# Products without use in the last five steps of a chunked recurrence on TensorE

## The edit

Two functions are added and called in the places where `logits` and `kk_means` would stand. `logit_filler(n)` issues the four products of `logits` (64 rows, 256 columns each, f32) on the data that lie in the buffer of block n, in steps n = 12 to 15; `mean_filler(n)` issues the product of `kk_means` (128 rows, 512 columns, f32) on the squares that are there, in steps 11 to 15. No one reads the results and no semaphore is raised. Each waits until the PSUM banks that it overwrites have been read.

```diff
+                def logit_filler(n):
+
+                    past(pe, b_d, n + 3, CB)
+                    past(pe, tok_d, n, 1)
+                    for k in range(2):
+                        for j in range(2):
+                            hs = rows(j)
+                            mm(bank[j][:, k * W:(k + 1) * W], wa[hs, k, :], zf[hs, n % 2, 2, :], start=True, stop=True)
+
+                def mean_filler(n):
+
+                    past(pe, b_d, n + 3, CB)
+                    past(pe, k_d, n + 1, CB)
+                    past_own(pe, o_d, n, 1)
+                    mm(bank[2], m.headmean[:], ksq[:].rearrange("p k t -> p (k t)"), start=True, stop=True)
+
                 def pool_product(b):
...
                     if EARLY <= n + 4 < BLOCKS:
                         logits(n + 4)
+                    elif BLOCKS <= n + 4 < BLOCKS + 4:
+                        logit_filler(n)
                     if there(n):
                         state(n, 0)
...
                     if there(n + 5):
                         kk_means(n + 5)
+                    elif BLOCKS <= n + 5 < BLOCKS + 5:
+                        mean_filler(n)
                     if there(n + 1):
                         joined(n + 1, 2, 0)
                         joined(n + 1, 2, 1)
```

## The program it belongs to

```python
h = rms_norm(x, norm_pre) * (1 + scale) + shift
q, k, v, f_logit, z_rwkv, p_pool, g = split(h @ w_in)
y = concat([fox_attention(q, k, v, f_logit),      # 8 heads
            rwkv7_time_mix(z_rwkv, ...),          # 4 heads
            multiscale_pool(p_pool, ...)]) * silu(g)
x = x + gate * rms_norm(y @ w_out, norm_post)

# rwkv7_time_mix, where the change acts
log_w = -DECAY_SCALE * sigmoid(w0 + tanh(wd) @ w2)   # logits of the decay
a = sigmoid(a0 + ad @ a2)                            # logits of the gate
kk = k * k_k / norm(k * k_k, over the head)          # mean squares
state = state * w_t + (state @ -kk_t) x (kk_t * a_t) + v_t x k_t     # for every position
o_t = state @ r_t
```

## The kernel as it stood

| | |
|---|---|
| time, median of 2 runs (1590.3 to 1592.87) | 1591.58 us |
| the profiled execution's own time | 1596.68 us |
| its span, slowest of 8 cores (core 3) | 1595.0 us |
| spans of the 8 cores | 1582.9 to 1595.0 us |
| mean granted TensorE clock of the cores | 0.932 to 0.940 |
| busy: TensorE (PE), VectorE (DVE), ScalarE (ACT), GpSimd (POOL) | 88%, 62%, 47%, 28% |
| steps 11 to 15 of the recurrence, core 3 | about 1210 to 1310 us |
| idle on TensorE before the first product of the attention | 21.76 us, up to 1331.31 us |

### One profiled run, no edit

One profiled execution on the slowest core, in us unless ns is written; L12 is line 12 of the kernel. 1 busy time (PEld: TensorE's weight loads), 2 busy tenths in 40 slices (PEclk: granted clock), 3 DMA queues, 4 the chain that ended last, 5 costly groups with the idle time before them and its releaser, 6 DMA issues. The chain is left out here.

```text
span 1595.0 us, 29243 instructions; the slowest of 8 cores (1582.9 to 1595.0 us)
## 1 busy us (share of the span) xinstructions
PE 1398.7 (88%) x11499; PEld 1022.1 (64%) x11499; DVE 981.5 (62%) x1761; ACT 754.9 (47%) x1407; POOL 451.2 (28%) x596
## 2 busy tenths in 40 slices
PE   5786989899989999999982399999999975899957
PEld 5772545646474656546561298888888972788933
DVE  3687555345552656255424777889898726899632
ACT  2332323333333333333126566888887544677832
POOL 1012303221302312130113312123233002788912
PEclk9999999999999999999995567999999975999979
DMA  8951142325342263212132212222111107853031
GB/s 264 311 179 60 61 80 60 41 99 50 104 38 83 63 91 60 87 59 36 60 41 78 52 35 76 46 67 66 34 48 25 28 1 170 194 125 95 3 106 53
DMA packets 131286, 128.74 MB, mean 81 GB/s; under 512 B 82726, under 2 KB 109449, under 8 KB 126505
## 3 DMA queue, kind: packets, MB, share of 16 engines
q1 hardware_dynamic: 130925, 126.79, 32.9%
q0 software_dynamic: 224, 0.08, 0.2%
HBM read 90.83 MB, written 36.00 MB: 80 GB/s over the span
## 5 line engine op out<-in xcount | busy, mean ns | idle before, releaser
L500 PE MATMUL pmm<-hh,wh 128*128 128x512 f16 (+3 forms) x832 | 268.8, 335 | 16.3 <-DVE vst L691 11.5
L500 PE MATMUL pmm<-hl,wh 128*128 128x512 f16 (+3 forms) x832 | 268.6, 335 | 0.0
L500 PE MATMUL pmm<-hh,wl 128*128 128x512 f16 (+3 forms) x832 | 268.6, 335 | 0.0
L674 DVE RECIPROCAL stdb<-stdb 128x512 f32<-128x512 f32 (+1 forms) x48 | 122.4, 2550 | 132.9 <-ACT stdb L609 132.9
L770 POOL CAST stage<-qn 128x512 f16<-128x512 f32 (+1 forms) x48 | 24.1, 503 | 507.8 <-DVE qn L680 507.8
L2143 ACT ACTIVATE p<-psc,xb,sc 128x512 f32<-128x512 f32 x160 | 124.3, 778 | 52.7 <-PE psc L2198 51.6
L2124 POOL TENSOR_TENSOR plo<-p 128x512 f16<-128x512 f32 x120 | 136.6, 1165 | 16.4 <-ACT p L2143 16.0
L500 PEld LDWEIGHTS pmm<-hh,wh 128*128 128x128 f16 x832 | 83.1, 100 | 90.5 <-DVE vst L691 12.2
L500 PEld LDWEIGHTS pmm<-hl,wh 128*128 128x128 f16 x832 | 83.0, 100 | 76.0 <-issue 12.4
L500 PEld LDWEIGHTS pmm<-hh,wl 128*128 128x128 f16 x832 | 83.0, 100 | 68.6 <-issue 1.3
L2255 DVE TENSOR_REDUCE mx<-pm 128x1 f32<-128x512 f32 x160 | 104.6, 684 | 21.6 <-PE pm L2170 20.7
(11 more groups left out here) (372 smaller groups left out, 3549.3 us busy)
## 6 DMA issues: line engine op xcount, KB each, us to landing
xt<-in_x SPq DMA_DIRECT2D x32, 512.0 KB, 8.5
wst<-in_w_in SPq DMA_DIRECT2D x8, 1860.0 KB
adaw<-in_ada_w SPq DMA_DIRECT2D x8, 1536.0 KB
scratch_z<-stage SPq DMA_DIRECT2D x40, 256.0 KB, 2.6
scratch_v<-vst SPq DMA_DIRECT2D x32, 260.0 KB, 9.3
v<-scratch_v SPq DMA_DIRECT2D x8, 1040.0 KB
scratch_k<-stage SPq DMA_DIRECT2D x32, 256.0 KB, 2.5
zf<-scratch_z SPq DMA_DIRECT2D x16, 256.0 KB, 2.6
```

The lines of the kernel that those rows point to most:

```text
L500: mm = nc.tensor.matmul(out, lhs(l, k), rhs(r, k), start=(k == 0 and c == 0), stop=(k == KT - 1 and c == 2))
L674: nc.vector.reciprocal(stdb[:, t], stdb[:, t]).then_inc(qk_rec, 1)
```

## Expected

TensorE was taken to bound the recurrence's end: about 8 us of added products, less 2 or 3 us from the clock, gave 5.5 us more than 1591.6, so 1597 us, range 1591 to 1602 us.

## On the chip

Run time stayed within half a per cent, up by 0.29%.

The changed kernel takes 1598.26 us in the median of 33 executions, the kernel before 1594.32 us in 32. In some executions the four cores of one half of the chip run slower at a lower granted clock; the ratios leave these out, and of the kernel with products in step 15 only, whose profiled execution was one of them (a clock of 0.81 on cores 0 to 3 in most of these steps), cores 4 to 7 alone are read. The ratio is 1.0029, with a 95% interval of 1.0018 to 1.0039: slower by 0.3%, about 4.6 us. The profiled execution took 1599.67 us, its span on the slowest core, core 1, is 1597.9 us, and the cores lie between 1584.3 and 1597.9 us.

What follows compares the result with a forecast made beforehand.

Steps and rivals of the forecast that it cites:

- added products would cost their own length: Steps 11 to 14: 1.07 us for four narrow products, 1.06 us for the wide one; 6.4 us for steps 12 to 14.
- the new waits would be met where they stand: Steps 11 to 15: awaited results are made earlier in the step, so step 11 gets only the wide product's 1.06 us.
- in step 15 the narrow products would fall in a wait for ScalarE: Step 15: four products fill a wait of some 0.47 us, leaving 0.6 us; the wide one runs behind the chain, for nothing.
- the clock would give back about 2 us: Second half of step 15: products before it recover part of the 5.3 us a full clock would save, about 2 us.
- fill only one gap of several: Step 15: its products fill one gap among several, so only about 2 us of the clock's 5.3 us was counted on.
- The whole price of the low clock: From 1297.98 to 1309.55 us, 10.5 us of work at half clock, which a full clock would shorten by 5.3 us.
- the attention's start would not change: Attention's start: it follows an idle stretch of over 20 us in either kernel, so its low clock should stay.
- The strongest way in which the kernel was not to become slower: Clock holds to step 15's end, 5.3 us back, and attention's first products get full clock earlier, another 4 us: 1590 us.

## Looking back

### Why the prediction was right, and where a term was off

The main cause of the outcome: TensorE sets the length of the last steps of the recurrence, so the products without use made steps 11 to 14 longer by 1.56, 1.93, 1.90 and 1.92 us, 7.3 us together, and the ones in step 15 got 2.9 us of that back, because they kept TensorE at 2.4 GHz for longer in a step in which it used to fall to 1.2 GHz. The net is +4.4 us in the stretch from step 10's product of the mean squares to the end of the last output, of a measured +4.6 us (ratio 1.0029). (The second half of step 15 is what TensorE does from chunk 1's right side to the end of the last output, the first half what it does for chunk 0.) With the products of steps 11 to 14 alone the stretch was 7.4 us longer than before, 109.25 against 101.9 us, and the kernel slower by 0.45%; with those of step 15 alone the stretch was 2.65 us shorter, and the kernel 0.9992 of the kernel before, which is no difference that can be told.

- The prediction was 5.5 us more than before, 1597 us in a range of 1591 to 1602 us. It was 4.6 us, and 1598.26 us; the kernel before, in more executions, took 1594.32 instead of 1591.58 us. That the absolute time came out within 1.3 us is in part luck: a base that was 2.7 us too low met an increase that was too high.
- That added products would cost their own length: right, with one length a little too large. The prediction took 1.07 us for the four narrow products and 1.06 us for the wide one from the useful products of the same form, 6.4 us for steps 12 to 14. The steps grew by 5.75 us. The four narrow products cost 1.06 us; the wide one, which did not have to wait here as its useful twin did, is followed by its successor after 0.95 us, and 0.09 us passed unused in its place before, so it costs 0.86 us net.
- That the new waits would be met where they stand: wrong in step 11. There the wide product overwrites a bank from which ScalarE is still evicting the core's own output, and TensorE stood for 0.46 us. With the waits left in and no product issued, step 11 grew by 0.62 us and steps 12 to 14 by nothing. Step 11 cost 1.56 us more in place of 1.06.
- That in step 15 the narrow products would fall in a wait for ScalarE and cost 0.6 us, and the wide one nothing: right. The first half took 5.75 us against 5.22 on cores that held the clock there, and the wide product starts 1.02 us behind the last output.
- That the clock would give back about 2 us: right in kind, too small. The second half of step 15 fell from 10.80 to 7.58 us in the mean, 3.2 us, and the first half loses less to the clock as well, about 0.2 us. On five of eight cores the clock was held to the end of the outputs, and there the second half took 6.79 us; where the clock fell first, on five cores of the kernel before, it had taken 11.57 us. The guess that the products "fill only one gap of several" and so count for little was the weak step: with 8 columns in place of 256 in the same gap the second half took 10.21 us, so the work in that one gap decides. The whole price of the low clock, which the prediction put at 5.3 us as half of 10.5 us of work, was also a little too large: 11.57 less 6.79 is 4.78 us, since not every length halves. Four records of 128 columns took 1.17 us at half clock and 0.66 us at full clock.
- That the attention's start would not change: right. Its first product follows the last output after about 21.5 us in both kernels, and the granted clock just before it is 0.50 in both.
- The strongest way in which the kernel was not to become slower had two parts. The first, that the clock holds to the end of step 15, came on five of eight cores; the second, a full clock earlier in the attention, did not show: from its first product to the end there were 262.4 us before and 261.5 us after in the mean, which is inside the scatter of the cores. Steps 11 to 14 cost more than the first gave back.

The Trainium skill, "TensorE: Matmul & The Clock Gate", section "What's actually happening", says that the array's clock is gated by how busy TensorE has been lately, with a cold state of 1.2 GHz and a warm one of 2.4 GHz. The traces agree: in these steps the granted clock is 1.00 or 0.50 and windows in between are mixtures of both, as the 1.00, 0.73 and 0.50 of three successive microseconds on core 4 of the kernel before. The same page of the Trainium skill, section "HAM oscillation — how this bites in real kernels", puts the price of time at half clock at one half of that time, which for a second half of 11.57 us would be an estimate of 5.8 us. The runs show 4.78 us, 11.57 less 6.79. Half of the difference is the waits for ScalarE of 0.56 and 0.47 us, which have the same length at either clock; the rest is that the records shrink by less than half, as those from 1.17 to 0.66 us.

What stays open: how much of the hold in step 15 is due to the denser steps before it. With products in step 15 alone the second half took 7.81 us in the mean of four cores, with all of them 7.58 us in the mean of eight; that is inside the scatter of 6.8 to 9.3 us. With the products of steps 11 to 14 alone the clock fell no later than before. And whether the kernel with products in step 15 alone is faster was not resolved for its slowest core: its ratio is 0.9992, with an interval of 0.9976 to 1.0008. The span in the mean over its cores was 2.0 us shorter, with a standard error of 0.8 us.

### What to carry to other kernels

Work without use that is to hold TensorE's clock belongs where the clock falls, and there into the gaps: here one microsecond of it in a gap of the last step gave back 2.9 us net, while 1 to 2 us of it in each of four steps that already ran at full clock cost 7.3 us. Look at the granted clock by step before filling. And where a stage repeats the same instructions, compare the lengths of its steps, which agreed between cores within 0.03 us, rather than times of the whole, which scatter by several us.

### What the runs showed of the hardware

- The clock fell in a step in which TensorE's longest idle stretch was 0.86 us, with 0.63 and 0.47 us beside it, after a step in which it was busy for 10.00 us in a window of 10 us. On three cores it fell 3.5 us after the start of the step, when only the one of 0.63 us and part of the one of 0.47 us had passed. No long pause was needed.
- When it falls differs between cores that run the same program: in the kernel before 3.5 to 10.1 us after the start of step 15, in the changed one 9.6 to 16.8 us. This spreads the second half of step 15 over 8.4 to 11.6 us before, while its waits of 0.86, 0.56 and 0.47 us agree between the cores within 0.01 us.
- Eight records of four products of 64 rows and 8 columns took 0.55 us from start to start of what followed, those of 256 columns 1.06 us: 32 times the columns for twice the time.
